# Log-forget rows of a paged cache fetched apart from the keys, and a new table of key loads

### What is the reference?

```python
def fox_sample(k_past, v_past, logf_past, q, k, v, logf):
    scale = hd ** -0.5
    lp = logf_past.astype(jnp.float32)
    suffix = lax.cumsum(lp, axis=1, reverse=True) - lp
    c_new = jnp.cumsum(logf, axis=1).transpose(0, 2, 1)
    s_past = jnp.einsum('bqhd,bkhd->bhqk', q, k_past).astype(jnp.float32) * scale
    s_past = s_past + suffix.transpose(0, 2, 1)[:, :, None, :] + c_new[..., None]
    ...
    p = jax.nn.softmax(jnp.concatenate([s_past, s_new], axis=-1), axis=-1).astype(v.dtype)
    o = jnp.einsum('bhqk,bkhd->bqhd', p[..., :P], v_past) + jnp.einsum('bhqk,bkhd->bqhd', p[..., P:], v)
```

### What does the change do?

The host now gives the keys and the log-forget values as two arrays. The log-forget rows are fetched by 64 DMAs of four rows of 128 values, two behind each of the weight chunks 64 to 95, straight into `past`, which GpSimd clears first; VectorE scans all 1024 columns at once after the last S5 step, and the key scores are added to it. The copies to `lf_tok` and the two groups of transposes `k_logf` are gone. The halves of the keys come in natural order, the key units follow a new table `K_AT` (78 to 145 where it was 80 to 134), the second addition of key scores comes after chunk 148 where it came after 136, the store of the HGRN sample states is issued after chunk 70 where it was after 72, and three small tiles move. The lists PRODUCTS and TOLD, which give the order of PSUM banks and of signals, follow suit (left out below).

```diff
@@ -102,8 +102,9 @@
 
 S5_AT = [17, 26, 35, 44, 64, 72, 80, 88]
 H_SMP = 3
-C_STATES, C_STATES_OUT = 34, 72
-K_AT = [80 + (24 * u) // 7 for u in range(8)] + [113 + 3 * u for u in range(8)]
+C_STATES, C_STATES_OUT = 34, 70
+C_LOGF = 64
+K_AT = [78 + (13 * u) // 3 + 2 * (u // 8) for u in range(16)]
 V_AT = [154 + (46 * u) // 15 for u in range(16)]
 H_AT, H_GAP = 106, 4
 
...
+        ident_ready consts_ready mlp_ready past_zero"""),
 }
 
@@ -262,7 +263,7 @@
     at_z = at_g + 2 * XB
     at_merged = at_z + 10 * ZB
     at_kv = at_merged + XB
-    at_fix = at_kv + 2 * 4 * (MIX + HEADS) * 4
+    at_fix = at_kv + 2 * 4 * MIX * 4
 
     def place(name, shape, dt, off):
         return nc.alloc_sbuf_tensor_at(name, shape, dt, offset=base + off)
@@ -278,8 +279,7 @@
     xl = place("xl", [P, KT, TOK], F32R, at_xl)
     x_t = place("x_t", [P, KT, TOK], F32, at_g)
     merged = place("merged", [P, KT, TOK], F32, at_merged)
-
-    kv = place("kv", [P, 2, 4, MIX + HEADS], F32, at_kv)
+    kv = place("kv", [P, 2, 4, MIX], F32, at_kv)
 
     def z(name, slot, dt=F32):
         return place(name, [P, MT, TOK], dt, at_z + slot * ZB)
@@ -326,7 +326,6 @@
     h0 = fix("h0", [P, 2, S5_TILES, DEC])
     ho = place("ho", [32, MIX], F32, off[0] + MIX * 4)
     v_tok = fix("v_tok", [P, 2, MIX])
-    lf_tok = place("lf_tok", [P, 4, HEADS, 32], F32, off[0])
     t8 = fix("t8", [DEC, MIX])
     vecs = fix("vecs", [P, 5, MT])
     lf_t = fix("lf_t", [HEADS, TOK])
@@ -336,10 +335,9 @@
     p_diag = place("p_diag", [P, P], F32, off[0])
     q_rows = fix("q_rows", [P, HEADS, DEC, DEC])
     c_rows = fix("c_rows", [HEADS, HEADS, 32])
-    at_rest = at_gate + N_GATE * 2 * TOK * 4 + S5_TILES * 16 * 4
-    qk_rows = place("qk_rows", [P, HEADS, 32], F32, at_rest)
-    fold = place("fold", [P, 32], F32, at_rest + 512)
-    osmp = place("osmp", [P, HEADS, DEC], F32, at_rest + 640)
+    qk_rows = fix("qk_rows", [P, HEADS, 32])
+    fold = fix("fold", [P, 32])
+    osmp = fix("osmp", [P, HEADS, DEC])
     sf = fix("sf", [P, 2, S5_TILES])
     hos = fix("hos", [P, 32])
 
@@ -460,14 +458,12 @@
             return sp.value_load(pt[0:1, n:n + 1], min_val=0, max_val=A["cache_k"].shape[0] - 1)
 
         def load_keys(u):
-
-            half, b = 1 - u // 8, u % 8
+            half, b = u // 8, u % 8
             pages = [page_register(8 * b + 4 * half + j) for j in range(4)]
             if u == 0:
                 sp.wait_ge(sem("h_store"), 16)
             if u >= 2:
                 sp.wait_ge(sem("kv_used"), u - 1)
-                sp.wait_ge(sem("lf_taken"), u - 1)
             for j, page in enumerate(pages):
                 src = A["cache_k"][ds(page, 1)].rearrange("o d c -> (o d) c")
                 sp.dma_start(kv[:, u % 2, j, :], src).then_inc(sem(f"kv{u % 2}"), 16)
@@ -476,11 +472,15 @@
             b, half = u // 2, u % 2
             pages = [page_register(8 * b + 4 * half + j) for j in range(4)]
             sp.wait_ge(sem("kv_used"), 16 + u - 1)
-            if u < 2:
-                sp.wait_ge(sem("lf_taken"), 16 + u - 1)
             for j, page in enumerate(pages):
                 src = A["cache_v"][ds(page, 1)].rearrange("o s c -> (o s) c")
-                sp.dma_start(kv[:, u % 2, j, 0:MIX], src).then_inc(sem(f"kv{u % 2}"), 16)
+                sp.dma_start(kv[:, u % 2, j, :], src).then_inc(sem(f"kv{u % 2}"), 16)
+
+        def load_logf(n):
+
+            b, page = n // 8, n % 8
+            src = A["cache_logf"][ds(page_register(n), 1)].rearrange("o h s -> (o h) s")
+            sp.dma_start(past[b:P:32, page * PAGE:(page + 1) * PAGE], src).then_inc(sem("logf"), 16)
 
         for n in range(FIRST + 4, END):
             load_chunk(n)
@@ -491,6 +491,11 @@
                 sp.wait_ge(*made("h_os", 1))
                 sp.dma_start(O["hgrn_sample"], s_smp[:, :, :]).then_inc(sem("h_store"), 16)
                 sp.wait_ge(sem("pt_loaded"), 16)
+            if C_LOGF <= n < C_LOGF + 32:
+                if n == C_LOGF:
+                    sp.wait_ge(*told("past_zero", 1))
+                load_logf(2 * (n - C_LOGF))
+                load_logf(2 * (n - C_LOGF) + 1)
             for u in range(16):
                 if n == K_AT[u] - 3:
                     load_keys(u)
@@ -572,15 +577,9 @@
         steps.do(pool.affine_select(out=causal[:, :], in_=causal[:, :], compare_op=ALU.is_ge, fill=NEG, base=0,
                                     pattern=[[-1, P]], channel_multiplier=1))
         steps.tell("mlp_ready")
-        pool.wait_ge(*made("h_vb", DEC))
-        steps.then(pool.memset(lf_tok[:, :, :, :], 0.0))
-        for u in range(16):
-
-            b = u % 8
-            pool.wait_ge(sem(f"kv{u % 2}"), 64 * (u // 2 + 1))
-            if u == 8:
-                pool.wait_ge(*made("k_logf", 1))
-            pool.tensor_copy(lf_tok[:, :, :, b], kv[:, u % 2, :, MIX:MIX + HEADS]).then_inc(sem("lf_taken"), 1)
+        pool.wait_ge(*told("branch3", 1))
+        steps.do(pool.memset(past[:, :], 0.0))
+        steps.tell("past_zero")
 
 
     @block.tensor
@@ -686,13 +685,6 @@
                                        q_rows[:, h, b, :], kv[:, u % 2, :, h * P:h * P + P], start=False,
                                        stop=True, tile_position=(0, 32 * h), skip_group_check=True)
             ins.then_inc(sem("kv_used"), 1)
-            if b == 7:
-                k_logf(half)
-
-        def k_logf(half):
-
-            pe.wait_ge(sem("lf_taken"), 8 * (half + 1))
-            transposes("k_logf", half, [(j * P, lf_tok[:, j, :, :].rearrange("p h m -> p (h m)")) for j in range(4)])
 
         def v_unit(u):
             b, half = u // 2, u % 2
@@ -702,7 +694,7 @@
                 pe.wait_ge(*told("f_ptt", 1))
             for j in range(4):
                 ins = nc.tensor.matmul(PS[32 * j:32 * j + 32, bank, :], ptt[:, 4 * half + j, :, :].rearrange("p h b -> p (h b)"),
-                                       kv[:, u % 2, j, 0:MIX], start=(half == 0), stop=(half == 1), tile_position=(0, 32 * j))
+                                       kv[:, u % 2, j, :], start=(half == 0), stop=(half == 1), tile_position=(0, 32 * j))
             ins.then_inc(sem("kv_used"), 1)
 
         def v_fold(b):
@@ -1727,6 +1719,11 @@
         s5_output(3)
         tell(dve, "s5_yd", 1)
 
+
+
+        dve.wait_ge(sem("logf"), 16 * 64)
+        then(V.tensor_tensor_scan(past[:, PAST:0:-1], ones[:, 0:1].to_broadcast([P, PAST]), past[:, PAST:0:-1], 0.0,
+                                  ALU.mult, ALU.add))
         weights(101)
         dve.wait_ge(*used(last_chunk(pass_of("branch", 3, 7))))
         dve.wait_ge(*told("gh_done", 1))
@@ -1790,17 +1787,7 @@
 
         def past_scores(half):
 
-
-
-            c0 = 512 * (1 - half)
-            c = slice(1 + c0, 1 + c0 + 512)
-            dve.wait_ge(*made("k_logf", half + 1))
-            if half == 0:
-                then(V.memset(past[:, PAST:1 + PAST], 0.0))
-            later = past[:, c0 + 511::-1] if c0 == 0 else past[:, c0 + 511:c0 - 1:-1]
-            then(V.tensor_tensor_scan(later, ones[:, 0:1].to_broadcast([P, 512]), PS[:, 6, 511::-1],
-                                      past[:, c0 + 512:c0 + 513], ALU.mult, ALU.add))
-            tell(dve, "empty_k_logf", 1)
+            c = slice(1 + half * 512, 1 + half * 512 + 512)
             dve.wait_ge(sem("kv_used"), 8 * (half + 1))
             then(V.tensor_tensor(past[:, c], past[:, c], PS[:, 7, :], ALU.add))
             tell(dve, "empty_k_rows", 1)
@@ -1844,7 +1831,6 @@
         weights(136)
         h_masked(NL)
         tell(dve, "h_att_done", 1)
-        past_scores(1)
         dve.wait_ge(*told("a_decay", NL + 2))
         then(V.tensor_tensor(heads(qe[:, :, :]), heads(dif[:, (NL + 1) % 2, :, :]), kt_[:, :, 0:SEQ], ALU.mult))
         tell(dve, "h_kd", 1)
@@ -1862,6 +1848,7 @@
 
         col = lambda n: small[:, n:n + 1]
         weights(148)
+        past_scores(1)
         then(V.tensor_reduce(col(60), past[:, 1:1 + PAST], AX.X, ALU.max))
         then(V.tensor_tensor(col(60), col(60), col(54), ALU.max))
         then(V.tensor_scalar(col(56), col(60), -1.0, None, ALU.mult))
@@ -2138,9 +2125,9 @@
     out["fox_bf"] = I["fox_bf"][0][:, None]
     out["page_table"] = I["page_table"].reshape(1, -1)
     pages = I["cache_k"].shape[1]
-    keys = I["cache_k"][0].transpose(0, 3, 2, 1).reshape(pages, P, MIX)
-    out["cache_k"] = np.concatenate([keys, I["cache_logf"][0]], axis=2)
+    out["cache_k"] = I["cache_k"][0].transpose(0, 3, 2, 1).reshape(pages, P, MIX)
     out["cache_v"] = I["cache_v"][0].reshape(pages, PAGE, MIX)
+    out["cache_logf"] = I["cache_logf"][0].transpose(0, 2, 1)
     out["state_hgrn"] = I["state_hgrn"][0].transpose(2, 0, 1, 3).reshape(P, DEC * HEADS, P)
     for n in ("hgrn_lb", "w_in", "s5_w_glu", "w_branch", "w_out", "w_ffn_up", "w_ffn_down"):
         out[n] = I[n]
```

(18 more changed lines are left out.)

### What does the profiler show before the change?

The page is one execution under the profiler, slowest core; times in us unless marked ns, Lnnn a source line. Parts: engine busy times, 40 slices in busy tenths (PEclk is TensorE's granted clock), DMA queues, the critical chain, the costliest instruction groups (busy, mean ns, idle before and its releaser), DMA issues.

```text
span 1879.0 us, 34134 instructions
## 1 busy us (share of the span) xinstructions
PE 1779.2 (95%) x13962; PEld 1705.2 (91%) x13962; DVE 1026.6 (55%) x1219; ACT 781.9 (42%) x850; POOL 11.9 (1%) x35
## 2 busy tenths in 40 slices
PE   6999999997899999999999699999999999999995
PEld 6999888886889988899999699999999999999994
DVE  7787587465466434355465644444444444454444
ACT  4554544454355342444433444444444443333331
POOL 1000000000000000000000000000000000000000
PEclk9999999999899999999999799999999999999997
DMA  6564457754556755756665165555555555565651
GB/s 219 160 191 135 138 178 235 221 182 150 163 152 197 254 185 186 222 164 180 190 188 180 53 192 178 178 178 178 178 178 178 178 178 180 181 183 159 181 168 46
DMA packets 308970, 329.58 MB, mean 175 GB/s; under 512 B 12159, under 2 KB 289923, under 8 KB 308612
## 3 DMA queue, kind: packets, MB, share of 16 engines
q1 hardware_dynamic: 306592, 325.36, 56.6%
q10 hardware_dynamic: 2276, 2.76, 0.4%
HBM read 322.31 MB, written 5.77 MB: 175 GB/s over the span
## 4 chain that ended last, share of the span: by engine, by line
PE 88%; DVE 4%; DMA 3%; ACT 2%; issue 1%; SPq 1%; DVEq 0%; ACTq 0%
PE ps L943 15%; PE ps L942 15%; PE ps L944 15%; PE ps L615 12%; PE ps L616 11%; PE ps L617 11%; DMA w_in_ring<-in_w_in 2%; PE ps L837 1%; PE ps L970 1%; DVE w_split L1369 1%; PE ps L704 1%; PE ps L685 1%; DMA w_in_ring<-in_w_branch 1%; ACT w_split L1008 1%; PE ps L653 0%
## 5 line engine op out<-in xcount | busy, mean ns | idle before, releaser
L1967 DVE TENSOR_TENSOR w_lo<-w_raw,w_hi 128x1024 fp32r<-128x1024 f32 x296 | 362.1, 1225 | 416.9 <-ACT w_hi L1283 408.6
L1283 ACT ACTIVATE w_hi<-w_raw 128x1024 fp32r<-128x1024 f32 x296 | 313.7, 1061 | 523.6 <-PE ps L944 518.8
L615 PE MATMUL ps<-xh,w_split 128*128 128x264 f32 x1680 | 492.5, 293 | 31.2 <-DVE w_split L1369 17.3
L616 PE MATMUL ps<-xl,w_split 128*128 128x264 f32 x1680 | 483.4, 288 | 0.0
L617 PE MATMUL ps<-xh,w_split 128*128 128x264 f32 x1680 | 482.6, 287 | 0.0
L1369 DVE TENSOR_TENSOR w_split<-w_in_ring,w_split 128x1024 fp32r<-128x1024 f32 x244 | 298.0, 1225 | 291.6 <-ACT w_split L1008 281.1
L1008 ACT ACTIVATE w_split<-w_in_ring 128x1024 fp32r<-128x1024 f32 x244 | 256.4, 1058 | 378.8 <-DMA w_in_ring<-in_w_in 306.2
L942 PE MATMUL ps<-xh,w_hi 128*128 128x264 f32 x1408 | 402.0, 286 | 10.2 <-DVE xl L2046 10.2
L943 PE MATMUL ps<-xl,w_hi 128*128 128x264 f32 x1408 | 402.7, 286 | 0.0
L944 PE MATMUL ps<-xh,w_lo 128*128 128x264 f32 x1408 | 401.9, 285 | 0.0
L615 PEld LDWEIGHTS ps<-xh,w_split 128*128 128x128 f32 x1680 | 323.0, 192 | 65.9 <-issue 34.3
(11 more groups left out here) (383 smaller groups left out, 1673.3 us busy)
## 6 DMA issues: line engine op xcount, KB each, us to landing
w_in_ring<-in_w_in SPq DMA_DIRECT2D x210, 512.0 KB, 3.8
w_raw<-in_w_ffn_up SPq DMA_DIRECT2D x176, 512.0 KB, 3.5
w_raw<-in_w_ffn_down SPq DMA_DIRECT2D x88, 512.0 KB, 3.6
kv<-in_cache_k SPq DMA_DIRECT2D x64, 258.0 KB, 3.5
w_in_ring<-in_w_branch SPq DMA_DIRECT2D x32, 512.0 KB, 4.8
kv<-in_cache_v SPq DMA_DIRECT2D x64, 256.0 KB, 3.4
w_raw<-in_w_out SPq DMA_DIRECT2D x32, 512.0 KB, 4.4
x_t<-in_x SPq DMA_DIRECT2D x8, 264.0 KB, 9.4
```

Of the source, the lines that this page charges most:

```text
L615: nc.tensor.matmul(out, w_split[:, slot, 0, c], right_h[:, k, :], start=first, stop=False)
L616: nc.tensor.matmul(out, w_split[:, slot, 0, c], right_l[:, k, :], start=False, stop=False)
L1283: A_(w_hi[:, n % RING2, :], raw[:, n % RING2, :], ACT.Copy).then_inc(sem("hi2"), 1)
L1967: V.tensor_tensor(w_lo[:, n % RING2, :], raw[:, n % RING2, :], w_hi[:, n % RING2, :], ALU.subtract).then_inc(sem("lo2"), 1)
```

### What were the times without the change?

| what | value |
|---|---|
| median of 3 runs | 1878.62 us (1874.72 to 1880.79) |
| profiled execution, its own time and its span | 1880.79 us, 1879.0 us |
| TensorE busy | 1779.2 us, 95% |
| VectorE, ScalarE, GpSimd busy | 1026.6, 781.9, 11.9 us |
| mean granted TensorE clock | 0.973 of full speed |
| DMA | 329.58 MB, 175 GB/s |
| log-forget transposes on TensorE | 8, of 128x128, 272 to 328 ns each, overlapped |
| key pages; value pages | 64 of 258 KB; 64 of 256 KB |

### What was expected?

The prediction took TensorE to bound the kernel and summed 12.0 (waits) + 8.4 (clock) + 4 (earlier stalls) + 1 (transposes) + 1.3 (scan) - 3 (loads and store) = 23.7 us, so about 1855 us, range 1840 to 1871.

### Faster or slower?

Change in run time: +0.77%.

The changed kernel took 1892.1 us, median of 5 runs (1886.61 to 1895.09), against 1877.25 us before: ratio 1.0077, 95% interval 1.0059 to 1.0094. It is 14.9 us slower. The prediction was 1855 us. The profiled execution took 1891.95 us with a span of 1890.2 us.

What follows compares the result with a forecast made beforehand.

Steps and rivals of the forecast that it cites:

- the price of the loads: 64 small log-forget loads, each about half a microsecond of issue, costing 3 us together with the hgrn_sample store two chunks earlier.
- the earlier store: The hgrn_sample store two chunks earlier, counted with the 64 log-forget loads at minus 3 us in all.
- The rival that the prediction named: 64 loads hold the queue through chunks 64 to 95, weights late: 30 us cost, some 22 gained, 1887 us; slower 0.09.
- VectorE waiting for all loads before its scan: Part of the way to a slower kernel: VectorE waits for all 64 loads before scanning; no size of its own.
- the table of key loads: Key loads spaced 4.3 chunks apart, not three, find buffers free at about their turn; the burst of weight chunks should vanish.
- TensorE's wait ahead of the score products: Between 440 and 560 us, TensorE's 12.0 us of waiting for VectorE ahead of HGRN score products was to go.
- the granted clock: Between 440 and 560 us, TensorE's clock was to rise from 0.93 to 1.0, worth 8.4 us.
- waits for the gates: Earlier stalls behind the gates, 9.9 us, of which 4 us were counted as gained.
- The transposes and the scan that left: Dropped transposes, about 1 us of TensorE; a 1.28 us scan leaving VectorE's chain ahead of the second score product, 1.3 us.

### Why was the prediction wrong?

**Main cause.** The changed kernel took 1892.1 us against 1877.25 because its 64 log-forget loads, each with a page number read into a register, made the sync engine's queue slower than TensorE, and that queue also issues the weights. The loads cost 42.3 us: the new table of key loads, with the log-forget values still coming with the keys, gave 1849.81 us. The table brought 27.5 us against the kernel before, and the difference is the 14.8 us by which the changed kernel is slower. With nothing changed but the loads moved to GpSimd's queue the kernel took 1848.25 us. With the loads left where they are but without the register read it took 1850.22 us. So the loads on that queue, reads included, are worth some 42 to 44 us, and their issues and transfers without the reads about 2, which is within the scatter.

**The step that failed: the price of the loads.** The prediction took half a microsecond for each load from the spacing of four key issues, 1.93 us, and booked 3 us in all, the earlier store included. At its own price the 64 loads are 32 us of the queue's time; it gave no reason why so little of it should reach the kernel's time, and it did not set the queue's time for a chunk against TensorE's. The term measured 42.3 us. In that figure the earlier store counts for about 2 us or nothing (1890.24 us with the store put back), and the transposes that left are already taken off.

The price of a load was also too low: the key issues run after their four reads are done, so that spacing holds no read. In the changed trace a load takes 1.5 to 1.8 us, of which 0.58 is the issue. Two loads and a chunk take 3.82 us, and a key unit (4 reads and 4 issues) 4.8 us more. Five units fall among the chunks 67 to 93, so that is 3.82 + 0.9 = 4.7 us for a chunk. TensorE, before the change, went from the end of the HGRN sample product after chunk 66 (259.9 us) to the last S5 output after chunk 93 (357.7 us) in 3.6 us for each chunk. In the changed kernel it needed 4.7 us for each (260.2 to 388.0 us), which is the queue's pace. The difference, 1.1 us over 27 chunks, is the 30 us by which the last S5 output is late. Against the kernel with the same table and without the loads that output is 36.7 us late (351.3 us there), and the first HGRN score product 44 us (448.1 against 403.8 us).

That there is a read could have been found before: the trace of the kernel before has 128 register loads of 265 ns in the median, and 152 ns of register work behind each. Its price there would not have been enough. An estimate from these two and the half microsecond of issue is some 0.9 us for a load and, with the chunk's own issue of some 0.45 us and the keys' 0.9, 3.2 us for a chunk, still under 3.6. What tips the sum is that a read between two issues, with its work, took 0.95 to 1.25 us in the changed trace.

**The rival that the prediction named had the mechanism.** Its strongest way to a slower kernel was: the loads with their register reads hold the queue through chunks 64 to 95, at a cost of 30 us against some 22 gained, 1887 us in all. That is what happened, at 42.3 us against 27.5. One link of it, VectorE waiting for all loads before its scan, did not: in the changed kernel the scan began 0.24 us behind VectorE's operation ahead of it, just as in the kernel of 1848.25 us with the loads on GpSimd's queue, where they had long landed.

**What held: the table of key loads.** The prediction said that the key loads, three chunks apart with two buffers, block the weights behind them, and gave the wider table 24.4 us. Put into the kernel before, with the second addition of key scores later as in the change, the table brought 27.5 us (1849.81 against 1877.3), TensorE's wait ahead of the score products fell from 12.0 to 2.8 us in the stretch of 440 to 560 us, and the granted clock rose from 0.93 to 0.99; of 7.6 us of waits for the gates between 260 and 400 us, 1.6 were left. In the changed kernel the table by itself was worth 18.7 us (1910.81 with the old one against 1892.1). Over all score products TensorE waited 19.2 us for VectorE before, 10.1 with the table alone and 8.5 in the changed kernel.

**What was small.** The transposes and the scan that left were given 2.3 us. The kernel with the table alone, which keeps them, took 1849.81 us, and the one with loads on GpSimd's queue, which has dropped them, 1848.25. The 1.6 us between them are within the scatter. The traces show it better: TensorE's wait ahead of the second score product was 7.22 us in the kernel before and with the table alone, and 5.60 us with the one early scan and the loads on GpSimd's queue, 1.6 us less where the scan had been given 1.3. The earlier store of the sample states, which the queue waited 6.8 us for, is not what made the kernel slower: put back two chunks it took 1890.24 us.

**Why it acts like a threshold.** With half of the loads the kernel took 1851.85 us, 40 us of the 42 back. The queue then needs about 2.0 us for a chunk and 0.9 for the keys, 2.9 us in all, under TensorE's 3.6, and it still waited 49.9 us for TensorE between 260 and 400 us. As long as the queue was ahead, its loads cost next to nothing; with the second half of them, at 4.7 us, it was behind, and TensorE took on its pace.

**The clock.** Between 260 and 400 us the granted clock was 0.96 before, 0.90 with the loads and 1.00 with the loads on GpSimd's queue, so a part of every stall is paid again in slow matmuls. In the kernel before, the 16 score matmuls behind a wait of 5.28 us took 3.78 us, where 16 without one took 1.79, about twice as long: the lower and the higher of the clock's two levels, 1.2 and 2.4 GHz. The Trainium skill, "TensorE: Matmul & The Clock Gate", section "What's actually happening", says that the engine's clock is throttled when it has been idle and released by activity; these numbers agree.

### What carries over to other kernels?

Before adding DMAs to a queue that feeds the bounding engine, add up that queue's whole time for each unit of its work, reads into registers included, and compare it with the bounding engine's time for the same unit. Below that line the added DMAs cost next to nothing (half of the loads: 1851.85 us); above it the difference is paid for every unit. Take the price of a register read from a place where it stands between issues, as it will in the new kernel. Where addresses come from a table in memory, try the loads on the queue of an engine with little to do (here GpSimd: 1848.25 against 1892.1 us). A load that waits for a buffer should be spaced so that the buffer is free at the place where the queue reaches it: the wider table brought 18.7 us beside the loads, and 27.5 us without them and with one step of VectorE moved.

### What did the runs show of the hardware?

- Between issues, a register read with its work cost more than the 0.58 us of the log-forget issue that it served. Behind a log-forget issue the read took 0.73 us, behind a weight issue 0.45 us and behind another read 0.27 us in the chain of the changed kernel, each with 0.16 us of register work and some gaps after it: 1.25 us and 0.95 us in all for the first two. That reads in a row are cheap says little of single reads between issues. The Trainium skill, "DMA: Bandwidth & Descriptors", section "Latency and other measured facts", gives a `tensor_load` a floor of about 0.6 us; here the records go from 0.26 to 1.31 us; for the short reads in a row, at 0.27 us, the measurement decides, and the page's figure is near the 0.73 us behind a DMA issue.
- GpSimd issued the same 64 loads in 75.6 us (203.7 to 279.3), 1.2 us for each, beside TensorE at full clock. The Trainium skill, "DMA: Bandwidth & Descriptors", section "Rules for kernel authors", says that spreading DMAs over issuing engines adds no bandwidth and only saves issue time. The sync queue's time, its reads included, was what was short here, and moving the loads off it was worth 43.9 us.
